# Joining two attention stages of a streaming encoder layer into one software-pipelined stage

**Trace summary.** How to read it: one execution, slowest core, us unless ns; L and a number is a source line. 1 busy time by engine, 2 the same in 40 slices (tenths; PEclk the granted TensorE clock), 3 DMA queues, 4 the chain that set the end, 5 groups by cost and what they waited for, 6 DMA issues and landing times. The chain is left out here.

```text
span 1427.8 us, 21020 instructions
## 1 busy us (share of the span) xinstructions
PE 1222.1 (86%) x7697; PEld 904.9 (63%) x7697; DVE 646.8 (45%) x1122; ACT 522.5 (37%) x1015; POOL 195.7 (14%) x325
## 2 busy tenths in 40 slices
PE   5999999998599988888789499954999999999910
PEld 5999999998355555556566388833555555555510
DVE  4432124420466643465454354355455445545436
ACT  3422212211255543355554322210445444444511
POOL 1102110112300000000000111110122222222115
PEclk9999999999599975699897699975999999999955
DMA  5312211211500000000184532136798999989546
GB/s 170 109 38 69 96 57 31 92 66 42 177 1 1 1 1 15 10 13 16 67 295 137 170 119 85 45 136 254 269 331 297 317 326 323 320 318 320 205 176 214
DMA packets 76152, 204.56 MB, mean 143 GB/s; under 512 B 13657, under 2 KB 34393, under 8 KB 67632
## 3 DMA queue, kind: packets, MB, share of 16 engines
q1 hardware_dynamic: 60416, 168.46, 34.3%
q0 software_dynamic: 15664, 35.09, 6.8%
HBM read 183.97 MB, written 37.09 MB: 155 GB/s over the span
## 5 line engine op out<-in xcount | busy, mean ns | idle before, releaser
L561 PE MATMUL psP<-w_hi,xn_hi 128*128 128x256 f32 (+1 forms) x864 | 249.3, 289 | 3.1 <-DVE xn_lo L446 2.0
L561 PE MATMUL psP<-w_lo,xn_hi 128*128 128x256 f32 (+1 forms) x864 | 243.8, 282 | 0.0
L561 PE MATMUL psP<-w_hi,xn_lo 128*128 128x256 f32 (+1 forms) x864 | 242.9, 281 | 0.0
L2205 PE MATMUL psG<-w_gu,xgT 128*128 (+1 forms) x528 | 240.4, 599 | 2.3 <-ACT xgT L2241 2.3
L2205 PEld LDWEIGHTS psG<-w_gu,xgT 128*128 128x128 f32 x528 | 98.5, 192 | 102.5 <-issue 97.2
L561 PEld LDWEIGHTS psP<-w_hi,xn_hi 128*128 128x128 f32 (+1 forms) x864 | 157.6, 182 | 4.2 <-DVE xn_lo L446 2.4
L561 PEld LDWEIGHTS psP<-w_lo,xn_hi 128*128 128x128 f32 (+1 forms) x864 | 157.6, 182 | 0.0
L561 PEld LDWEIGHTS psP<-w_hi,xn_lo 128*128 128x128 f32 (+1 forms) x864 | 157.5, 182 | 0.0
L357 ACT ACTIVATE nat<-psP 128x256 f32<-128x256 f32 (+1 forms) x104 | 39.9, 383 | 234.9 <-PE psP L561 234.9
L2307 DVE TENSOR_TENSOR down_lo<-w_dn,down_hi 128x1024 fp32r<-128x1024 f32 x66 | 77.9, 1222 | 81.2 <-ACT down_hi L2249 81.2
L798 DVE TENSOR_TENSOR_SCAN E<-E,edge 128x257 f32<-128x257 f32 (+7 forms) x32 | 84.0, 2625 | 0.5 <-ACT E L766 0.5
(11 more groups left out here) (313 smaller groups left out, 2155.1 us busy)
## 6 DMA issues: line engine op xcount, KB each, us to landing
w_gu<-in_w_gate SPq DMA_DIRECT2D x33, 1024.0 KB, 7.3
w_gu<-in_w_up SPq DMA_DIRECT2D x33, 1024.0 KB, 7.2
w_dn<-in_w_down SPq DMA_DIRECT2D x33, 1024.0 KB, 7.4
w<-in_w_in SPq DMA_DIRECT2D x18, 512.0 KB, 3.7
y<-expert_rows SPq DMA_DIRECT2D x16, 512.0 KB, 6.7
Kc<-in_cache_sb_k SPq DMA_DIRECT2D x4, 1024.0 KB, 5.9
Vc<-in_cache_sb_v SPq DMA_DIRECT2D x8, 512.0 KB, 6.7
Kc<-in_cache_diff_k SPq DMA_DIRECT2D x4, 1024.0 KB, 10.6
```

What stands on the lines that cost most here:

```text
L561: last = nc.tensor.matmul(psP[0:m, u % NPS, 0:BW], x[:, c, tok], y[b % 2][:, c, :], start=first, stop=final)
L2205: last = nc.tensor.matmul(psG[:, :].rearrange("p (o g f) -> p o g f", o=1, g=2), xgT[:, c, :], gu5[:, ds(slot, 1), :, c, :], start=(c == 0 ...
```

**Starting point.**

| what | value |
|---|---|
| time of the profiled execution, and its span | 1429.9 us, 1427.8 us |
| PE busy, PEld busy | 1222.1 us (86%), 904.9 us (63%) |
| DVE, ACT, POOL busy | 646.8, 522.5, 195.7 us |
| stick-breaking stage: start of the first and last score instruction on PE | 362.8 us, 503.2 us |
| differential stage: start of the first and last value matmul | 521.6 us, 702.1 us |
| experts: first matmul `psG<-w_gu,xgT` x528 | 240.4 us busy, 599 ns each |
| experts on DVE: reciprocal x33, addition x33 | 57.8 us, 10.2 us |

**Task.**

```python
q, k, v for 8 stick-breaking heads of 64 and for 4 differential heads (2 maps of 64, values of 128) = rms_norm(h) @ w_in
# stick-breaking, strictly causal
log_keep = where(visible, -softplus(z), 0)            # z = q k / 8
between  = reverse_cumsum(log_keep) - log_keep
o_sb = where(visible, exp(log_sigmoid(z) + between), 0) @ v
# differential, causal by chunks of 64
p = softmax(where(visible, s, -inf));  o_df = rms_norm((p0 - lam * p1) @ v)
h = h + concat(o_sb, o_df) @ w_out
h = h + moe(rms_norm(h))     # top 1 of 4 groups, then top 2 of 8 experts: (silu(x wg) * (x wu)) @ wd
```

**Modification.** The two attention stages become one, `attend`: step k works at stick-breaking job k and at differential job k together. Stick-breaking jobs go up through the blocks of queries, differential jobs down, so that a step has about the same number of key blocks throughout. TensorE's instructions of a step are ordered in five blocks: values of the stick-breaking job k - 1; masks, third group of transposes, transposes, values of the differential job k - 1 and transposes; scores; transposes; scores of second chunks. The sums of both kinds share one PSUM bank (`psO`), each score kind has one pair of banks. The sigmoid becomes a tanh on ACT and a multiply-add on GpSimd; the row maximum becomes a copy of the negated scores to SBUF with a running minimum on DVE; the exponential reads SBUF; reciprocals and coefficients move from DVE to GpSimd. Buffers move in SBUF, and `mixT_sb` lies on `qT_sb`. In the experts the copy of `psG` to SBUF goes, and the gate is one Sigmoid on ACT in place of an exponential, an addition and a reciprocal; the next tile's first matmul waits for `h_ready` instead of the copy. The diff, cut to its core (the removed functions stand above):

```diff
+            g["qT_sb"] = w_out_stack.enter_context(nc.sbuf_tensor("qT_sb", [P, HP, FULL * P], F32, side="right"))
+            g["mixT_sb"] = g["qT_sb"]
             with ExitStack() as qs:
-                for n in ("sb", "df"):
-                    g["qT_" + n] = sb(qs, "qT_" + n, [P, HP, FULL * P])
+                g["qT_df"] = qs.enter_context(nc.sbuf_tensor("qT_df", [P, HP, FULL * P], F32, side="right"))
                 with ExitStack() as st:
                     n_stores = project(nc, A, g, st, sb, sem)
-                g["w_out"] = w_out_stack.enter_context(nc.sbuf_tensor("w_out", [P, KC, 512], F32, side="right"))
-                g["w_out_in"] = sem(w_out_stack, "w_out_in")
-                g["mixT_sb"] = w_out_stack.enter_context(nc.sbuf_tensor("mixT_sb", [P, HP, FULL * P], F32, side="right"))
                 for n in ("sb", "df"):
-                    g["v_" + n] = att.enter_context(nc.sbuf_tensor("v_" + n, [P, FULL, 512], F32, side="right"))
-                g["v_df_in"] = sem(att, "v_df_in")
-                for part in (attend_sb, attend_df):
-                    with ExitStack() as st:
-                        part(nc, A, g, st, sb, sem)
+                    g["v_" + n] = sb(att, "v_" + n, [P, FULL, 512])
+                with ExitStack() as st:
+                    attend(nc, A, g, st, sb, sem)
+            g["w_out"] = w_out_stack.enter_context(nc.sbuf_tensor("w_out", [P, KC, 512], F32, side="right"))
+            g["w_out_in"] = sem(w_out_stack, "w_out_in")
             with ExitStack() as st:
                 stacked(nc, A, g, st, sb, sem)
...
+    sjobs = [(i, r) for i in range(FULL) for r in range(HP)]
+    djobs = [(i, r) for i in reversed(range(FULL)) for r in range(HP)]
...
+    def even(n):
+        step = 16 * -(-n // (16 * -(-n // 512)))
+        return [(a, min(a + step, n)) for a in range(0, n, step)]
...
+    def s_groups(j):
+        n = sjobs[j][0] + 1
+        return [list(range(a, min(a + 4, n))) for a in range(0, n, 4)]
...
+    psZs = st.enter_context(nc.psum_tensor("psZs", [P, 2, 512], F32))
+    psZd = st.enter_context(nc.psum_tensor("psZd", [P, 2, 512], F32))
+    psTs = st.enter_context(nc.psum_tensor("psTs", [P, 2, 512], F32))
+    psTd = st.enter_context(nc.psum_tensor("psTd", [P, 512], F32))
     psO = st.enter_context(nc.psum_tensor("psO", [P, 512], F32))
...
+        def sigmoid(j, c):
+            a, b = s_chunks(j)[c]
+            pool.wait_ge(tanh_done, s_unit[(j, c)] + 1)
+            u = view(j)[:, :, a:b]
+            nc.gpsimd.tensor_scalar(u, u, -0.5, 0.5, ALU.mult, ALU.add).then_inc(sig_done, 1)
+        def factors(j):
+            pool.wait_ge(p_ready, 2 * j + 2)
+            nc.gpsimd.tensor_tensor(rZ[:, 2 * j:2 * j + 2], Z[:, 2 * j:2 * j + 2], minus[:, :], ALU.pow) \
+                .then_inc(rZ_ready, 1)
+            pool.wait_ge(rZ_ready, j + 1)
+            nc.gpsimd.tensor_scalar(cf[:, j:j + 1], Z[:, 2 * j:2 * j + 1], rZ[:, 2 * j + 1:2 * j + 2],
+                                    g["lam"][:, 4:5], ALU.mult, ALU.mult).then_inc(cf_ready, 1)
...
+        for k in range(-2, NJ):
+            if 0 <= k + 1 < NJ:
+                if len(s_chunks(k + 1)) > 1:
+                    sigmoid(k + 1, 1)
+                factors(k + 1)
+            if k + 2 < NJ:
+                sigmoid(k + 2, 0)
+            if k == -1:
+                difference(0)
+            if k % HP == 0 and k // HP + 1 < FULL:
+                difference(k // HP + 1)
...
+        def s_scores(j, c):
+            i, r = sjobs[j]
+            a, b = s_chunks(j)[c]
+            u = s_unit[(j, c)]
+            if u >= 1:
+                pe.wait_ge(tanh_done, u)
             for h in range(2):
                 d = slice(64 * h, 64 * h + 64)
+                last = nc.tensor.matmul(psZs[:, h, 0:b - a], g["qT_sb"][d, r, P * i:P * i + P], g["kT_sb"][d, r, a:b],
+                                        start=True, stop=(b < s_keys(j)))
+            if b < s_keys(j):
+                last.then_inc(zs_full, 1)
+        def s_mask(j, c):
+            a, b = s_chunks(j)[c]
+            if b == s_keys(j):
                 for h in range(2):
+                    last = nc.tensor.matmul(psZs[:, h, b - a - P:b - a], identb[:, :], s_maskb[:, :],
                                             start=False, stop=True)
+                last.then_inc(zs_full, 1)
...
+        def s_values(j):
+            i, r = sjobs[j]
+            pe.wait_ge(Ts_kept, last_of(s_group, s_groups, j) + 1)
+            if j == 0:
+                pe.wait_ge(vlT_kept, 1)
+            else:
+                pe.wait_ge(od_kept, j)
+            if r == 0:
                 pe.wait_ge(dv_ready, i + 1)
+            for t in range(i + 1):
                 for h in range(2):
                     c = P * r + 64 * h
+                    last = nc.tensor.matmul(psO[64 * h:64 * h + 64, 0:P], dv[:, t, c:c + 64], wTs[:, 2 * t + h, :],
                                             start=(t == 0), stop=(t == i))
+            last.then_inc(pvs_done, 1)
...
+        for k in range(-2, NJ + 1):
+            now = 0 <= k < NJ
+            sg = s_groups(k) if now else []
+            dg = d_groups(k) if now else []
+            sc = s_chunks(k + 2) if k + 2 < NJ else []
+            dc = d_chunks(k + 2) if k + 2 < NJ else []
+            if k >= 1:
+                s_values(k - 1)
+            if 0 <= k + 1 < NJ:
+                if len(s_chunks(k + 1)) > 1:
+                    s_mask(k + 1, 1)
+                if len(d_chunks(k + 1)) > 1:
+                    d_mask(k + 1, len(d_chunks(k + 1)) - 1)
+            if k >= 1 and len(d_groups(k - 1)) > 2:
+                d_transposes(k - 1, 2)
+            if sg:
+                s_transposes(k, 0)
+            if k >= 1:
+                d_values(k - 1)
+            if dg:
+                d_transposes(k, 0)
+            if sc:
+                s_scores(k + 2, 0)
+                d_scores(k + 2, 0)
+                s_mask(k + 2, 0)
+                if len(dc) == 1:
+                    d_mask(k + 2, 0)
+            if len(sg) > 1:
+                s_transposes(k, 1)
+            if len(dg) > 1:
+                d_transposes(k, 1)
+            if len(sc) > 1:
+                s_scores(k + 2, 1)
+            for c in range(1, len(dc)):
+                d_scores(k + 2, c)
...
+        def half_tanh(j, c):
+            a, b = s_chunks(j)[c]
+            act.wait_ge(zs_full, s_unit[(j, c)] + 1)
             if c == 0 and j >= NE_:
+                act.wait_ge(Ts_full, last_of(s_group, s_groups, j - NE_) + 1)
+            if j == 0:
                 act.wait_ge(edge_ready, 1)
+            nc.scalar.activation(view(j)[:, :, a:b], psZs[:, :, 0:b - a], ACT.Tanh, scale=0.5).then_inc(tanh_done, 1)
...
+        def softmax_exp(j, h):
+            m, n, c = 2 * j + h, d_keys(j), len(d_chunks(j)) - 1
+            act.wait_ge(z_kept, 2 * d_unit[(j, c)] + h + 1)
+            C = (Ca[j % 2], Cb[j % 3])[h]
+            nc.scalar.activation(C[:, 0:n], C[:, 0:n], ACT.Exp, scale=-1.0, bias=nm[:, c, m:m + 1],
+                                 accum_out=Z[:, m:m + 1]).then_inc(p_ready, 1)
...
+        for k in range(-2, NJ + 1):
+            now = 0 <= k < NJ
+            if k >= 1 and len(d_groups(k - 1)) > 2:
+                keep_Td(k - 1, 2)
+            if 0 <= k + 1 < NJ and len(s_chunks(k + 1)) > 1:
+                half_tanh(k + 1, 1)
+            if now:
+                keep_Ts(k, 0)
+            if 0 <= k + 1 < NJ:
+                softmax_exp(k + 1, 0)
+            if k >= 1:
+                keep_od(k - 1)
+            if now:
+                keep_Td(k, 0)
+            if 0 <= k + 1 < NJ:
+                softmax_exp(k + 1, 1)
+            if k + 2 < NJ:
+                half_tanh(k + 2, 0)
+            if now and len(s_groups(k)) > 1:
+                keep_Ts(k, 1)
+            if now and len(d_groups(k)) > 1:
+                keep_Td(k, 1)
...
+        def keep_z(j, c):
+            a, b = d_chunks(j)[c]
+            u = d_unit[(j, c)]
+            dve.wait_ge(zd_full, u + 1)
+            if c == 0 and j >= 3:
+                dve.wait_ge(Td_full, last_of(d_group, d_groups, j - 3) + 1)
+            for h in range(2):
+                m = 2 * j + h
+                C = (Ca[j % 2], Cb[j % 3])[h]
+                if c >= 1:
+                    dve.wait_ge(z_kept, 2 * u - 1 + h)
+                nc.vector.tensor_scalar(C[:, a:b], psZd[:, h, 0:b - a], -1.0,
+                                        nm[:, c - 1, m:m + 1] if c else None, ALU.mult, ALU.min,
+                                        accum_out=nm[:, c, m:m + 1]).then_inc(z_kept, 1)
...
+        for k in range(-2, NJ + 1):
+            if k >= 1:
+                keep_os(k - 1)
+            if 0 <= k + 1 < NJ:
+                if len(d_chunks(k + 1)) > 1:
+                    keep_z(k + 1, len(d_chunks(k + 1)) - 1)
                 scan(k + 1)
             if k + 2 < NJ:
                 keep_z(k + 2, 0)
             if 0 <= k + 1 < NJ:
```

(239 more changed lines are left out.)

270 lines of the change are left out of this document (7 added, 263 removed).

**After the run.** The edit saved 4.9% of the run time.

The kernel takes 1355.38 us (1353.71 to 1364.4) where the kernel before takes 1428.63 us beside it: a ratio of 0.9507, 95% interval 0.945 to 0.9565, 73 us less. The profiled execution of the new kernel has a span of 1352.2 us.

What follows compares the result with a forecast made beforehand. TensorE was taken to bound the attention stretch: 272 us of steps plus some 15 us to fill and drain, about 290 us for 340, 50 us saved. With perhaps 2 us in the experts, 1426 - 52 = 1374 us, range 1343 to 1408.

Steps and rivals of the forecast that it cites:

- One's matmuls fill the other's waits: Joined attention stage: with both kinds side by side, matmuls of one run during waits of the other; about 50 us saved.
- 243 us of TensorE work: Attention stage at full clock: stick-breaking work 125 us and differential work about 118 us, or 7.6 us a step.
- Over 8 us for the chain, so 8.5 us a step: Late attention steps: mask, tanh, GpSimd multiply-add, scan and transposes in one chain; 8.5 us a step taken, 272 us.
- 2 us or more for GpSimd: Multiply-add in the late-step chain, estimated from GpSimd's 1.5 us for 512 two-input elements.
- The 15 us for filling and draining: Joined attention stage: some 15 us to fill and drain, on top of 272 us of steps.
- The clock stays at half through most of the stage: Joined stage: single score bank waits keep TensorE patchy, 243 us become nearly 490, kernel about 1560 us; slower given 0.08.
- Perhaps 2 us in the experts: Experts: TensorE and weight loads stay the limits; the shorter gate saves perhaps 2 us at the end.

**Why the prediction was right, and where a term was off.**

The forecast was 1374 us, in a range from 1343 to 1408; measured were 1355.38 us, 73 us below the kernel before where 52 had been forecast. The direction and the place are right: 70.0 of the 75.6 us between the two profiled spans lie in the attention stage, which went from 339.6 to 269.6 us. The mechanism that was named, one kind's work in the other's waits, is there too, but more than half of those 70 us came from the clock and from the order of TensorE's work.

**The main cause is that TensorE, which bounds the stage, works through its matmuls faster and with fewer waits; three parts of it were measured one after the other.** With nothing but the differential jobs reversed, the old kernel's stage ended 25.0 us earlier (1404.54 us in all): most of the half clock was gone and TensorE's idle time stayed (40.7 and 42.4 us). With the two kinds joined, and the rest of the rewrite with them, but TensorE's order scattered to 270 runs of one array shape, nearly the old kernel's 283, it ended 28.1 us earlier still (1371.97 us in all), some 18 us of that idle time that went away. With the order in blocks, 162 runs, it ended 17.8 us earlier again (1355.38 us), at the same idle time. 25.0 + 28.1 + 17.8 = 70.9 us, the 70.0 us and the 0.9 us by which the new stage starts earlier. These are ends in one trace each; the medians of the whole kernels are 20.8, 32.6 and 16.6 us apart, so each part is known to some 5 us. How the steps add depends on their order; another order wasn't run.

**"One's matmuls fill the other's waits": right, but the smaller part.** TensorE's idle time in the stage fell by 15.8 us, from 40.7 to 24.9, and its busy time by 55.2 us, from 300.3 to 245.1, for the same scores, transposes and values. With the new step split into two passes, first all stick-breaking jobs and then all differential jobs, TensorE idled 58.8 us and the kernel took 1428.56 us, so the filled waits are the joining's. Some 10 us of busy time that went away with the joining weren't taken apart.

**"243 us of TensorE work": near the measured 245.1 us, but by luck.** It was worked out at full clock throughout, from old jobs in their old order. That the clock would be full was taken without a reason; it came true but for some 40 us at the start (0.58 and 0.70 granted in two stretches of 25 us). Two errors nearly cancel. The count was too low for the old order: with the differential jobs reversed the two old stages hold 139.92 and 133.73 us of busy time at granted clocks of 0.92 and 0.96, which scaled with the clock is about 257 us (an estimate), not 243. And the sum left the grouping out, though the new order has 162 runs of one array shape for 283. The grouping is worth 17.8 us, or 0.165 us for each change of shape; the joined stage's 245.06 us at a granted clock of 0.95 are about 233 us by the same estimate. The diff showed the blocks, and the old kernel's timeline of PE had the price:

```profile
483.54 0.66 PE L722 MATMUL psO<-wT,dv 128*64 128x128 f32 x8
484.13 0.44 PE L705 MATMUL psT<-const,E 128*128 128x128 f32 x2
484.77 0.88 PE L722 MATMUL psO<-wT,dv 128*64 128x128 f32 x12 [0.20 <-ACT wT L775]
485.57 0.66 PE L705 MATMUL psT<-const,E 128*128 128x128 f32 x4
```

Eight values take 0.59 us to the start of the next group and twelve 0.80 us: 0.0525 us for each further one, so that 0.17 us of each group is for being a group. The Trainium skill, "TensorEngine Tiling (Array Packing)", Key Properties, says that changing the tiling mode drains TensorE; the joined kernel with the scattered order agrees: 0.165 us for each change, booked as busy time.

**"Over 8 us for the chain, so 8.5 us a step": the term that was mis-sized.** The step was taken to be set by a chain of mask, tanh, GpSimd's multiply-add, scan and transposes, with 2 us or more for GpSimd. The multiply-add takes 1.25 us for 1024 elements. The chain, on the timeline of all engines:

```profile
599.67 0.28 PE L758 MATMUL psZs<-sb_maskb,identb 128*128 128x128 bf16 x2
...
599.99 1.03 ACT L897 ACTIVATE E<-psZs 128x1024 f32<-128x1024 f32 x1 [2.21 <-PE psZs L758]
600.02 2.13 POOL L713 TENSOR_SCALAR E<-E 128x1024 f32<-128x1024 f32 x2
...
602.18 4.43 DVE L969 TENSOR_TENSOR_SCAN E<-E,edge 128x2049 f32<-128x2049 f32 x1 [0.70 <-POOL E L713]
...
608.64 1.04 PE L771 MATMUL psTs<-const,E 128*128 128x128 f32 x8
```

From the mask's start to the scan's end at 606.61 us are 6.9 us, and the transposes that need this scan start at 608.64 us, 2.0 us after its end: here the step doesn't wait for the chain. The scan before starts at 594.70 us, 7.48 us earlier: from 525 to 600 us TensorE's own work, 24.82 of 25 us busy between 575 and 600 us, sets the step. In the last steps, whose differential jobs are the smallest, other engines set it in part: TensorE is busy for 21.67 us between 600 and 625 us, and waits up to 0.79 us for VectorE's copy out of the sum bank that both kinds share and up to 1.11 us for ScalarE's copy of transposes. The 2 us came from a two-input operation of 512 elements at 1.5 us, which did not carry over to this one-input one. Over the stage a step takes 7.8 us, from the first differential value matmul at 388.2 us to the last at 631.2 us in 31 steps; 32 steps of 8.5 us were 272 us. The 15 us for filling and draining were too few: the first differential value matmul stands at 388.2 us, 26 us after the first score. In the first steps TensorE waits up to 2.6 us for the copy of a score bank, at a reduced clock.

**"The clock stays at half through most of the stage", the strongest way to be slower: it didn't happen.** From 425 us on the granted clock is 1.00. That it can fall with the new step and its single score banks is seen in the kernel that runs the two kinds in two passes, 1428.56 us: there 0.52 is granted in two stretches of 25 us. Whether the banks are the reason was not tried. The price of this case, about 1560 us, was summed loosely: 490 us in place of 340 on 1426 us make 1576 us. The Trainium skill, "TensorE: Matmul & The Clock Gate", What's actually happening, has the throttled state as the default that activity releases. The rows agree in part: with large jobs first the old differential stage was granted 0.93 and 1.00 in the stretches from 525 to 575 us, and with small ones first it stood at 0.50 for some 70 us while PE's records show it busy for 22 of 25 us.

**"Perhaps 2 us in the experts": right, as far as the traces can tell.** From the first gate matmul to the last copy of the results it was 372.0 us and is 369.6 us, though an exponential, an addition and a reciprocal of 1.75 us went out of each of 33 tiles: TensorE is busy for 25 of 25 us in most of those stretches, before and after. The three other kernels' traces have the same two gates: with the old one the experts took 372.0 and 374.2 us, with the new one 369.6, 367.4 and 370.8 us. Every new one is below every old one, but traces with the same gate differ by up to 3.4 us.

**What to carry to other kernels.**

Where TensorE is shown busy nearly all the time, ask what the busy time consists of: clock and changes of array shape, 25.0 and 17.8 us here, were booked as busy time and stood in no list of waits. Count the changes that an order makes before and after, and price them from groups of two lengths in the trace. Two stages with waits of their own, joined in one step, lived with single score banks here: TensorE idled 24.9 us, against 58.8 us with the same banks and one kind after the other. That the two kinds run through the blocks in opposite directions, so that each step has about the same work, was not tried by itself.

**What the runs showed of the hardware that was not expected.**

Raising two elements in each partition to a power took GpSimd 0.70 us at the least and up to 3.75 us in the joined stage. One of 3.64 us, from 595.97 to 599.61 us, lay mostly within a VectorE scan (594.70 to 599.13 us); whether the scan holds it up wasn't tried.

The granted clock doesn't go by the size of a job alone. Four score matmuls of a differential job against 272 keys took 0.73 us near the end of the old stage with its jobs reversed (at 658.75 us) and 1.28 us in the kernel with the new step in two passes (at 682.94 us, in a stretch with 0.52 granted where PE's records show 24.41 of 25 us busy). Which difference between the two decides was not found.
